# The top-k tail through PSUM, tie and rank work split between h's parts, and gMLP inputs ahead of the turns

## What was changed

The change has several parts. The tie comparison of GpSimd (14 instructions in one run) is split in three between the low parts of h, and ScalarE's ranks and high parts are put in another order; one modulation product fewer comes ahead of them. The search of the low half is cut at other places by the sliding-window work. The tail of the top-k keeps its intermediate values in PSUM. The third gMLP input comes ahead of the sliding-window values, the fourth ahead of the first turn. The sums of the modulation on ScalarE are dealt out otherwise around the features, and VectorE's mod and scale_g steps stand ahead of the last halo features. rms2 lies in PSUM, and three multiplications take another form.

```diff
-FIRST_SUMS = 4
+FIRST_SUMS = 3
@@ GpSimd
+            pool.tensor_tensor(swa_bias[:], swa_bias[:], swa_bias_in[:], ALU.add).then_inc(swa_bias_ready, 1)
             norm_low(2)
-            pool.tensor_tensor(swa_bias[:], swa_bias[:], swa_bias_in[:], ALU.add).then_inc(swa_bias_ready, 1)
-            norm_low(3)
...
-            for i in range(HB):
-                ins = pool.tensor_scalar(t_b[:, i], s2_b[:, i], own[:, i:i + 1], None, ALU.is_equal)
-            plink(ins)
+            def ties(i0, i1):
+                for i in range(i0, i1):
+                    ins = pool.tensor_scalar(t_b[:, i], s2_b[:, i], own[:, i:i + 1], None, ALU.is_equal)
+                return ins
+            ties(0, 4)
+            norm_low(3)
+            ties(4, 9)
             norm_low(4)
+            plink(ties(9, HB))
+            norm_low(5)
             pool.tensor_tensor(t_b, t_b, before[:].unsqueeze(1).to_broadcast([P, HB, 64]), ALU.mult).then_inc(ties_counted, 1)
-            norm_low(5)
             norm_low(6)
-            ada_product(4)
             norm_low(7)
-            ada_products(5, 8)
+            ada_products(FIRST_SUMS, 8)
...
-            ada_products(11, 16)
+            ada_products(11, 14)
             pool.wait_ge(unit_out, OUT["c"])
-            pool.wait_ge(ada_weighted, 16)
+            pool.wait_ge(ada_weighted, 14)
...
-            for j in range(16, LATE):
+            for j in range(14, LATE):
@@ ScalarE
             ada_sums(0, FIRST_SUMS)
+            norm_high(2)
             act.wait_ge(own_ready, 1)
             compare(0)
             rank(0, 1)
+            norm_high(3)
             copy_out("k0", k[:, 0], pair(0))
-            for kk in range(2, KD):
+            for kk in range(4, KD):
+                rank(kk - 3, kk - 2)
                 norm_high(kk)
-                rank(kk - 1, kk)
-            rank(KD - 1, KD + 1)
-            ada_sums(FIRST_SUMS, FIRST_SUMS + 2)
-            rank(KD + 1, KD + 2)
+            rank(KD - 3, KD + 1)
...
-            ada_sums(15, 18)
+            ada_sums(15, 19)
             squares(3, ((0, 1),))
...
+            ada_sums(19, 20)
             squares(4, ((0, 0), (1, 0)))
...
-            ada_sums(18, LATE)
+            ada_sums(20, 22)
             act.wait_ge(y_turned, 3)
             for g in range(2):
                 features_out(g, bank(3, P * g, P))
+            ada_sums(22, LATE)
             act.wait_ge(y_turned, 5)
@@ VectorE
-            search(low_half, 15, 6)
+            search(low_half, 15, 9)
...
-            search(low_half, 5, 1)
+            search(low_half, 8, 4)
...
-            search(low_half, 0, 0)
+            search(low_half, 3, 0)
...
-            vlink(dve.tensor_tensor(bound[:], bound[:], sign[:], ALU.mult))
-            vlink(dve.tensor_scalar(score[:], score[:], sign[:], None, ALU.mult))
+            vlink(dve.tensor_scalar(bound[:], bound[:], sign[:], 0.0, ALU.mult, ALU.add))
+            vlink(dve.tensor_scalar(score[:], score[:], sign[:], 0.0, ALU.mult, ALU.add))
...
-            dve.wait_ge(keys_ranked, 2 * HB - 1)
-            vlink(dve.tensor_tensor_scan(run[:], equal[:], score[:], 0.0, ALU.add, ALU.bypass))
-            vlink(dve.scalar_tensor_tensor(out=equal[:], in0=run[:], scalar=wanted[:], in1=equal[:], op0=ALU.is_le, op1=ALU.mult))
-            vlink(dve.scalar_tensor_tensor(out=score[:], in0=score[:], scalar=bound[:], in1=equal[:], op0=ALU.is_le, op1=ALU.subtract))
-            vlink(dve.tensor_tensor(score[:], score[:], barred[:], ALU.max))
+            dve.wait_ge(logits_out, 3)
+            place_ps = pair(0)
+            vlink(dve.tensor_tensor_scan(place_ps, equal[:], place_ps, 0.0, ALU.add, ALU.bypass))
+            vlink(dve.scalar_tensor_tensor(out=place_ps, in0=place_ps, scalar=wanted[:], in1=equal[:], op0=ALU.is_le, op1=ALU.mult))
+            vlink(dve.scalar_tensor_tensor(out=place_ps, in0=score[:], scalar=bound[:], in1=place_ps, op0=ALU.is_le, op1=ALU.subtract))
+            vlink(dve.tensor_tensor(score[:], place_ps, barred[:], ALU.max))
@@ norm_mixers
-                    rows = y[:, b].rearrange(parts, m=4)[:, mixers]
-                    scales = y_rec[:, 4 * b + mixers.start:4 * b + mixers.stop]
-                    dve.tensor_tensor(rows, rows, scales.unsqueeze(2).to_broadcast([P, mixers.stop - mixers.start, W]),
-                                      ALU.mult).then_inc(y_scaled, 1)
+                    for m in range(mixers.start, mixers.stop):
+                        rows = y[:, b, W * m:W * m + W]
+                        ins = dve.tensor_scalar(rows, rows, y_rec[:, 4 * b + m:4 * b + m + 1], 0.0, ALU.mult, ALU.add)
+                    ins.then_inc(y_scaled, 1)
@@ VectorE, between the halo features
             halo_features(slice(0, 2), bank(4, 0, HALO * 2), 4)
+            dve.wait_ge(ada_rest_summed, LATE)
+            vlink(dve.tensor_tensor(mod[:, 2 * KD:5 * KD], ada[:, 2 * KD:5 * KD], b_ada[:, 2 * KD:5 * KD], ALU.add))
+            vlink(dve.scalar_tensor_tensor(out=scale_g[:, 1], in0=mod[:, 4 * KD:5 * KD], scalar=1.0, in1=norm_g[:, 1],
+                                           op0=ALU.add, op1=ALU.mult))
             halo_features(slice(2, 4), bank(4, 0, HALO * 2), 6)
...
-            dve.wait_ge(ada_rest_summed, KD)
-            vlink(dve.tensor_tensor(mod[:, 2 * KD:3 * KD], ada[:, 2 * KD:3 * KD], b_ada[:, 2 * KD:3 * KD], ALU.add))
             for g in range(KD):
...
-            dve.wait_ge(ada_rest_summed, LATE)
-            vlink(dve.tensor_tensor(mod[:, 3 * KD:5 * KD], ada[:, 3 * KD:5 * KD], b_ada[:, 3 * KD:5 * KD], ALU.add))
-            vlink(dve.tensor_scalar(scale_g[:, 1], mod[:, 4 * KD:5 * KD], 1.0, None, ALU.add))
-            vlink(dve.tensor_tensor(scale_g[:, 1], scale_g[:, 1], norm_g[:, 1], ALU.mult))
             dve.wait_ge(root2_ready, 1)
-            vlink(dve.reciprocal(rms2[:], root2[:]))
+            vlink(dve.reciprocal(bank(4, 0, L), root2[:]))
             for g in range(KD):
-                dve.scalar_tensor_tensor(out=h2[:, g], in0=x2[:, g], scalar=scale_g[:, 1, g:g + 1], in1=rms2[:],
+                dve.scalar_tensor_tensor(out=h2[:, g], in0=x2[:, g], scalar=scale_g[:, 1, g:g + 1], in1=bank(4, 0, L),
                                          op0=ALU.mult, op1=ALU.mult).then_inc(norm2_scaled, 1)
@@ TensorE
             mixer_input(1)
+            mixer_input(2)
             pe.wait_ge(swa_pt_out, 2)
...
             tr.then_inc(halo_turned, 1)
-            mixer_input(2)
+            mixer_input(3)
             turn(0)
-            mixer_input(3)
             turn(1)
```

More of the change, by code:

```diff
@@ L164, in build @@
         gate_lo = [at("gate_lo_0", [P, 2, D], ki_at)]
-        run = at("run", [P, S], place[0])
         versus = at("versus", [P, 2, HK], place[0], BF16)
@@ L233, in build @@
         root2 = at("root2", [P, L], place[0])
-        rms2 = at("rms2", [P, L], place[0] + 544)
         win = new("win", [P, 2, ZC])
@@ L826, in _ @@
             copy_out("v1", v[:, 4:8], pair(2).rearrange("p (t c) -> p t c", c=W))
+            ada_sums(FIRST_SUMS, FIRST_SUMS + 1)
+            copy_out("dq1", dq[:], ps[:, 0].rearrange("p (t c) -> p t c", t=2)[:, :, 0:L])
+            ada_sums(FIRST_SUMS + 1, FIRST_SUMS + 2)
+            rank(KD + 1, KD + 2)
+            copy_out("dk", dk[:], bank(1, 0, W))
             ada_sums(FIRST_SUMS + 2, FIRST_SUMS + 3)
-            copy_out("dq1", dq[:], ps[:, 0].rearrange("p (t c) -> p t c", t=2)[:, :, 0:L])
             rank(KD + 2, KD + 3)
-            copy_out("dk", dk[:], bank(1, 0, W))
-            rank(KD + 3, KD + 4)
-            ada_sums(FIRST_SUMS + 3, FIRST_SUMS + 4)
             copy_out("dv", dv[:], bank(4, 0, W).rearrange("p (t c) -> p t c", c=P))
-            rank(KD + 4, HB)
-            ada_sums(8, 9)
+            rank(KD + 3, HB)
+            ada_sums(FIRST_SUMS + 3, 7)
             copy_out("q1", q[:], ps[:, 1].rearrange("p (t c) -> p t c", t=2)[:, :, 0:L])
-            ada_sums(9, 10)
+            ada_sums(7, 9)
             def logits_copied(hd):
@@ L858, in _ @@
             act.activation(swa_pt[:].rearrange("p h t c -> p (h t c)"), pair(2), ACT.Copy).then_inc(swa_pt_out, 1)
-            ada_sums(10, 11)
+            ada_sums(9, 11)
             act.wait_ge(swa_turned, 2)
@@ L1257, in norm_mixers @@
                 dve.wait_ge(y_root_ready, roots)
-                parts = "p (m c) -> p m c"
                 rec = y_rec[:].rearrange("p (b m) -> p b m", m=4)[:, :, mixers]
```

## What the kernel has to compute

```python
mod = cond @ w_ada[l] + b_ada[l]                 # 6 x 1024 modulation values
sh1, sc1, g1, sh2, sc2, g2 = split(mod, 6)
h = rms_norm(x, norm1_g[l]) * (1.0 + sc1) + sh1
z = h @ w_in[l]                                  # za, zq, zk, zv, zqi, zki, zwi, zc, zdq, zdk, zdv
ya = gmlp_mixer(za, ...)                         # gelu, layer norm, spatial gating in blocks of 128
yb = dsa_mixer(...)                              # indexer score, lax.top_k(score, 256), attention on the chosen keys
yc = pool_mixer(zc, ...)                         # trailing means over 2/4/8/16, minus identity
yd = swa_mixer(...)                              # sliding window attention with sinks
y = _rms(stack([ya, yb, yc, yd])) * mix_out_g[l] # per mixer, 256 features each
x = x + g1 * (y @ w_out[l])
h = rms_norm(x, norm2_g[l]) * (1.0 + sc2) + sh2
x = x + g2 * conv_glu(h, ffn_w_up[l], ffn_conv_w[l], ffn_conv_b[l], ffn_w_down[l])
return rms_norm(x, final_g)
```

## The kernel as it stood

| | |
|---|---|
| time, median of 2 runs | 387.71 us (387.01 to 388.41) |
| the profiled execution's own time | 386.74 us |
| its span, slowest core (core 0) | 384.9 us |
| spans of cores 0 to 3, granted clock | 383.3 to 384.9 us, 0.818 to 0.825 |
| spans of cores 4 to 7, granted clock | 375.1 to 378.4 us, 0.876 to 0.886 |
| busy: PE, DVE, ACT, POOL | 325.9, 280.6, 237.9, 202.1 us |

### Its profile

One profiled execution on the slowest core, in us unless ns is written; L12 is line 12 of the kernel. 1 busy time (PEld: TensorE's weight loads), 2 busy tenths in 40 slices (PEclk: granted clock), 3 DMA queues, 4 the chain that ended last, 5 costly groups with the idle time before them and its releaser, 6 DMA issues.

```text
span 384.9 us, 5244 instructions; the slowest of 8 cores (375.1 to 384.9 us)
## 1 busy us (share of the span) xinstructions
PE 325.9 (85%) x1858; PEld 278.7 (72%) x1858; DVE 280.6 (73%) x446; ACT 237.9 (62%) x430; POOL 202.1 (53%) x137
## 2 busy tenths in 40 slices
PE   3426998989989999991999948297999999999992
PEld 1023664539979997771999947296999999999991
DVE  0576945799999999999955714957688776766764
ACT  3756875946959897530577743375658766655553
POOL 2026765895999677799890723825175221122200
PEclk9999988888888888885689978877888888888886
DMA  7999998999100899843059483987987999997001
GB/s 191 330 332 336 314 262 239 304 259 341 44 2 0 220 254 304 267 169 100 16 167 301 177 271 93 290 280 224 304 284 210 297 355 341 310 258 253 0 3 54
DMA packets 26860, 84.26 MB, mean 219 GB/s; under 512 B 3993, under 2 KB 6689, under 8 KB 26834
## 3 DMA queue, kind: packets, MB, share of 16 engines
q1 hardware_dynamic: 22400, 69.48, 58.5%
q10 hardware_dynamic: 4434, 14.45, 11.6%
HBM read 83.35 MB, written 0.56 MB: 218 GB/s over the span
## 4 chain that ended last, share of the span: by engine, by line
PE 60%; DVE 17%; ACT 7%; DMA 6%; POOL 4%; issue 3%; SPq 1%; DVEq 0%; ACTq 0%; POOLq 0%
PE ps L1808 12%; PE ps L1755 8%; DMA h<-in_x 5%; PE ps L1459 5%; PE ps L1485 4%; PE ps L1477 3%; PE ps L1778 3%; PE ps L1779 3%; PE ps L1780 3%; PE ps L1538 3%; PE ps L1709 2%; PE ps L1658 2%; POOL h_lo L558 1%; POOL rank_t L592 1%; PE ps L1495 1%
## 5 line engine op out<-in xcount | busy, mean ns | idle before, releaser
L547 POOL TENSOR_TENSOR side<-side,cond 128x1024 f32<-128x1024 f32 x32 | 82.8, 2613 | 26.4 <-DMA side<-in_w 26.1
L738 ACT ACTIVATE side<-side 128x1024 f32<-128x1024 f32 x32 | 33.7, 1052 | 18.1 <-POOL side L547 16.0
L671 POOL TENSOR_TENSOR gate_lo<-more_slots,gate_hi 128x1024 fp32r<-128x1024 f32 x5 | 12.4, 2482 | 37.0 <-ACT gate_hi L950 37.0
L975 ACT ACTIVATE conv<-ps,conv_w 128x128 f32<-128x128 f32 x22 | 10.1, 458 | 33.2 <-DVE ps L1336 33.2
L671 POOL TENSOR_TENSOR gate_lo<-ring,gate_hi 128x1024 fp32r<-128x1024 f32 x5 | 12.8, 2566 | 31.5 <-ACT gate_hi L950 31.5
L1755 PE MATMUL ps<-gate_hi,h_hi 128*128 128x256 f32 x88 | 26.9, 306 | 0.0
L1755 PE MATMUL ps<-gate_lo,h_hi 128*128 128x256 f32 x88 | 26.8, 304 | 0.0
L1755 PE MATMUL ps<-gate_hi,h_lo 128*128 128x256 f32 x88 | 26.8, 304 | 0.0
L1808 PE MATMUL ps<-h,more_slots 128*128 128x130 f32 x112 | 17.4, 325 | 6.8 <-ACT h L965 6.8
L1360 DVE TENSOR_TENSOR down_lo<-ring,down_hi 128x1024 fp32r<-128x1024 f32 x10 | 19.9, 1990 | 4.4 <-ACT down_hi L995 4.4
L1808 PE MATMUL ps<-h,ring 128*128 128x130 f32 x160 | 23.0, 307 | 0.0
(11 more groups left out here) (359 smaller groups left out, 1014.9 us busy)
## 6 DMA issues: line engine op xcount, KB each, us to landing
ring<-in_w SPq DMA_DIRECT2D x46, 512.0 KB, 8.7
side<-in_w ACTq DMA_DIRECT2D x27, 512.0 KB, 6.0
spare<-in_w SPq DMA_DIRECT2D x23, 512.0 KB, 7.7
more_slots<-in_w SPq DMA_DIRECT2D x21, 512.0 KB, 8.5
h<-in_x SPq DMA_DIRECT2D x4, 1024.0 KB, 13.5
side<-in_w SPq DMA_DIRECT2D x7, 512.0 KB, 21.0
ring<-in_w SPq DMA_DIRECT2D x3, 1024.0 KB, 22.6
more_slots<-in_w SPq DMA_DIRECT2D x2, 1024.0 KB, 22.7
```

Source lines behind the costliest of these rows:

```text
L547: pool.tensor_tensor(slot(unit), slot(unit), cond[:], ALU.mult).then_inc(ada_weighted, 1)
L671: pool.tensor_tensor(r(gate_lo[u][:, 1]), slot(("gate", 2 * p + 1)), gate_hi[u][:, 1], ALU.subtract).then_inc(gate_low_odd, 1)
L738: act.activation(t, t, ACT.Copy, accum_out=ada[:, c:c + 1]).then_inc(ada_rest_summed, 1)
```

## A guess before measuring

The prediction took hand-overs to TensorE as the bound: 8.5 + 5 + 6 = 19.5 us gained, less 2 for a lower clock, so 387.7 - 17.5 = 370.2 us, range 363 to 379.

## Timing with the edit

The kernel now needs 4.5% less time.

The changed kernel takes 371.04 us (median of 12 runs, 365.87 to 374.35) beside 386.95 us before (10 runs, 384.56 to 388.69). The ratio is 0.9551, interval [0.9504, 0.9598]: 4.5% faster, about 17 us.

The account below looks back on a forecast made before the run.

Parts of the forecast that it names:

- its two halves: The gain up to the features, 8.5 us, and the gain behind the mixers, 11 us.
- The feature copies: Output projection: the first feature copies no longer stand behind ScalarE's last two modulation sums, saving 5 of TensorE's 5.7 us wait.
- Mod and scale_g off the path: Before the feed-forward: small steps leave the path and the multiply avoids queuing, saving 6 us of its 6.8 and the residual.
- The passes through PSUM: VectorE's top-k tail: through PSUM the scan takes 2.3 us and three other passes 1.25 each, 8 us less.
- VectorE's wait for the sliding-window logits: Three search counts now follow the sliding-window logits, so VectorE waits there for TensorE, about 3 us lost.
- The one-column product: The product at L1199 was to fall from 2.3 us to 0.2.
- TensorE's 1.7 us wait for the low part of h: Splitting the ties on GpSimd was to remove this 1.7 us wait for h_lo.
- Up to the features: 8.5 us: Everything ahead of the features, from top-k tail, one-column product and split ties less losses, was to save 8.5 us.
- The 1.5 us that the prediction gave back for the gelu's wait: The third gMLP input's gelu, behind a table load, would be awaited before the pool product, about 1.5 us lost.
- The allowance of 2 us for a lower clock in denser work: Subtracted from the summed gain: denser work would get a lower granted clock, costing 2 us.
- keeps the shift: The feed-forward stays dense on TensorE, so the time gained ahead of it is kept.

## Afterwards

### Why the prediction was right, and in which step it was wrong

The forecast was 370.2 us with a range of 363 to 379; measured were 371.04. The direction and the larger of its two halves were right for the stated reasons. One step was wrong by more than half, and an allowance that had the wrong sign made up for part of it. That the total came within 1 us is so in part luck: the two halves measured by themselves (0.9708 and 0.9916, together 0.9627) make 3.7%, about 14 us, and not 17.5.

**The main cause.** Two thirds of the gain or more come from the hand-overs behind the mixers: ScalarE's copies of the first two feature tiles no longer stand behind the last modulation sums, VectorE's mod and scale_g steps no longer stand between the residual and the second norm, and the reciprocal root is read from PSUM. That part alone, put into the kernel before, took 373.94 us beside 384.31, ratio 0.9708 [0.9643, 0.9773], 11.2 us; the change without it took 380.58, ratio 0.9916 [0.9874, 0.9959], 3.2 us. How the 11.2 us divide among the three pieces is read from the traces below and was not timed apart.

**The feature copies: right, and worth more than was said.** The prediction counted 5 us of TensorE's 5.7 us wait. The wait fell from 5.5 to 0.4 us on core 4. Beside it the second pass itself became shorter: from its start to that of the third took 7.7 us before and 4.8 after, because 16 of its matmuls, which took 3.67 us together behind the long wait, take 1.95 behind a short one; the granted clock was 0.63 there (226 to 234 us) and is 1.00 now (222.5 to 227).

**Mod and scale_g off the path: right.** The prediction counted 6 us for three small steps of 2.3 us each and for the multiply with its factor in PSUM. From the third pass to the feed-forward took 14.3 us on core 4 before and 8.0 after; the wait at the feed-forward fell from 6.8 to 2.4 us. The eight multiplies take 2.17 us together instead of 3.24.

**The passes through PSUM: right in length, but most had nothing left to escape.** The prediction said 2.3 us for the scan and 1.25 for the rest, 8 us less; measured were 2.29, 1.29, 1.29 and 1.23, and 6.2 us for the tail instead of 14.1. The rule behind it stands in the Trainium skill, "SBUF — State Buffer", section "SBUF: two separate sides": VectorE and GpSimd share one pair of SBUF ports, which a VectorE instruction with two SBUF inputs takes for its whole length against a GpSimd instruction that reads SBUF, and the other engine waits. By that rule an operand in PSUM takes the pass out of the queue, and the trace agrees: with five products beside it (two of them moved back ahead of the pooling work) the scan took 2.29 us in PSUM, and 4.32 in SBUF in the kernel before. But in the changed kernel GpSimd does only three products before its short pooling steps, so most of the tail would have been fast anyway. With the four passes back in SBUF, three of them took 1.28 to 1.33 us, the scan 4.33 on four cores and 2.29 on the other four, and the kernel 368.41 us beside 384.31, by the medians 0.959. PSUM itself was worth 2 us on VectorE on half of the cores, and nothing that can be told from these runs in the end.

**VectorE's wait for the sliding-window logits: right.** About 3 us were said, and VectorE idles 2.6 us there on core 6, where it idled 0.9 before; the scan starts 31.8 us behind the first of these logits, where it was 25.7. The one-column product fell from 2.32 to 0.21 us, as said. The mult-add-zero form brought nothing to a wide tile (the sign flip of score took 2.74 us instead of 2.81). And with the ties split TensorE's 1.7 us wait for the low part of h is gone.

**The step that failed: "Up to the features: 8.5 us."** Its own terms, gains of 8, 2.1 and 1.7 us less 3 and 1.5, make 7.3 and not 8.5. It let the sooner halo maximum, and an idle stretch filled with the third gMLP input, run through to the output projection. Measured are 3.2 us (1.6 to 4.8) for the whole part ahead of the features, and in the profiled run the output projection began 1.1 to 2.3 us later than before on cores 4, 6 and 7 and 1.2 us sooner on core 5. The halo's maximum did come 6.0 us sooner on core 6, but the idle time behind it moved instead of going away. From the halo's transposes to the halo's rows core 4 took 27.3 us before and 32.4 after, all cores 26.9 to 27.6 before and 29.1 to 34.6 after. Two things that the prediction did not have stand in that stretch.

The first is VectorE's masks. GpSimd is done with its pooling work at 177.1 us on core 6, where it was at 193.1, and goes back to the modulation products just when VectorE masks the logits of the four heads. On five cores the masks took 3.35 and three times 1.95 us instead of 1.22 to 1.46, 4 us more in all, and there the stretch took 32.3 to 34.6 us; on the three cores on which two masks stayed at 1.22 it took 29.1 to 29.3. With two modulation products put back ahead of the pooling work all four masks took 1.22 to 1.34 us on cores 6 and 7, and from the sliding-window logits to the halo's rows these cores took 71.3 and 68.8 us, where the changed kernel took 75.5 and 74.3. So the masks are a cause by what the traces show. The time neither confirms nor denies it: that kernel's ratio was 0.9561 [0.9516, 0.9605], against 0.9551 and 0.9642 in two measurements of the changed kernel, and on its other six cores one or two masks still met products.

The second is TensorE's waits and its clock. ScalarE gets to the copy of the first turned tile only behind the third exponential, and to the later ones behind the table load and the gelu. On core 6 TensorE waits 3.0 and 1.5 us there, and its granted clock falls: 0.66 and 0.54 between 191 and 206 us, where it was 0.81 and 0.87, so that 16 matmuls of the values take up to 3.51 us instead of 2.25 at most. With both inputs ahead of the turns nothing is left for TensorE to do while the first tile is copied, but that is the smaller part: with both inputs put back the stretch still took 28.4 to 33.3 us, and TensorE still waited 2.4 to 3.3 us for the gelu's output on six of the eight cores. That kernel took 367.44 us, where the changed kernel on the same chip took 369.46 (ratios 0.9498 [0.9436, 0.9559] and 0.9642 [0.956, 0.9724]): moving the inputs brought nothing and probably cost something.

The 1.5 us that the prediction gave back for the gelu's wait was of the right kind and too small: it counted the wait itself, which is 0.8 to 2.8 us by core, and left out the wait for the copied tile ahead of it and the clock behind both.

**The allowance of 2 us for a lower clock in denser work: wrong in sign where the gain is.** Behind the mixers, from 214 to 240 us, the granted clock rose from 0.87 to 0.93 on core 4, with the long waits gone. In the feed-forward it was the same before and after, 0.96 on core 4 and 0.94 on core 6. The clock fell in the turns, and there behind waits, not behind dense work. The prediction's "keeps the shift" held within 0.5 us on core 4; on core 6 the feed-forward took 131.9 us instead of 128.8, and why was not traced.

**What stays open.** How the loss divides between the masks, ScalarE's order of copies and TensorE's clock was not tried apart: no run frees the masks on all cores, and none has both the inputs and the products at their old places. A run with the first copy ahead of the third exponential would tell what the copies cost. Nor was the split of ties, ranks and search cuts timed by itself.

### What to carry to other kernels

A wait that is filled is a gain only if the work that fills it was not already filling another: look for what stood between a hand-over and its use before moving it, since a late tile costs its wait and, behind it, matmuls at the lower clock. Small steps of 8 columns cost 2 us each when GpSimd's wide instructions run beside them, so put them into idle time of their own engine, ahead of the last data that their user needs. And before an operand goes to PSUM to get out of GpSimd's way, check in the timeline that GpSimd is really at a wide instruction then; once its order is changed, the delay can turn up at a later pass, as it did at the masks.

### What the hardware showed that was not expected

- After short waits the granted clock can stay low for long: on core 6 TensorE was busy without a gap from 198 to 206 us, at 0.54, and was back at 1.0 only from 211 us on, behind waits of 3.0 and 1.5 us that had ended by 197.2 us. The cores of one execution differ: on core 0 of the same execution the halo's rows came at 207.84 us, 4.8 us before core 6, with the same program; its masks met products only twice (1.22, 1.22, 2.85 and 1.95 us), core 6's four times. Spans of one execution so lay between 360.9 and 368.4 us.
- An instruction of VectorE can pay for a GpSimd product with a part of its length only: masks beside products took 1.95 us three times and 3.35 once, where the same mask beside short instructions takes 1.22.
